# One-column state products of a retention layer, turned around: query columns stationary in four strips, states moving

## The edit

The eight updated states of a head become moving operands of 256 columns, and the query column becomes the last of 32 stationary columns. Four sample rows write to four partition strips of 32 of bank 7, the next four to the other half of the bank; only the last partition of each strip is wanted. ScalarE copies the whole bank to the buffer `OR` in SBUF, TensorE turns it by four 128x128 transposes back into bank 7, and ScalarE takes the 16 wanted columns. All eight products of a head now stand behind block 4 of the projection, the transposes behind the projection.

```diff
--- before.py
+++ after.py
@@ -227,6 +227,7 @@
         GS2 = region("odd", "GS2", 3, T, at=at_km)
         FV = region("odd", "FV", 4, T, at=at_sc)
         V3 = region("odd", "V3", 2, EV, dt=F32R, at=at_sc + 4 * T)
+        OR = SQ[:, 4:8, :].rearrange("p k t -> p (k t)")[:, 0:4 * EV].rearrange("p (h n) -> p h n", h=2)
         OD = SQ[:, 0:4, :].rearrange("p (u a) t -> p u a t", u=2)
         OQ = SQ[:, 4:8, :].rearrange("p (u a) t -> p u a t", u=2)
 
@@ -624,7 +625,7 @@
                                ST[h % 4].rearrange("p (b e) -> p b e", e=EV)).then_inc(s_sto[h % 4], 16)
                 if h + 4 < H:
                     pool.wait_ge(s_sto[h % 4], 16)
-                    pool.wait_ge(s_os, h + 1)
+                    pool.wait_ge(s_os, 2 * h + 1)
                     state_in(h + 4)
             for h in range(H):
                 pool.wait_ge(s_rpe, h + 1)
@@ -983,22 +984,28 @@
                                   V3[0:96, h % 2, :], start=True, stop=True)
                     last.then_inc(s_out, 1)
 
-            def sample_outputs(h, first, n):
-
-                if first == 0:
-                    pe.wait_ge(s_new, 4 * (h + 1))
-                    if h >= 1:
-                        pe.wait_ge(s_ose, h)
-                for i in range(first, first + n):
-                    j, b = i // NS, i % NS
-                    last = mm(PB[7][:, i:i + 1], ST[h % 4][:, b * EV + j * P:b * EV + (j + 1) * P],
-                              QT[:, h, SEQ + b:SEQ + b + 1], start=True, stop=True)
-                if first + n == 2 * NS:
-                    last.then_inc(s_os, 1)
+            def sample_rows(h):
+
+                pe.wait_ge(s_new, 4 * (h + 1))
+                if h >= 1:
+                    pe.wait_ge(s_ose, 2 * h)
+                for r in range(2):
+                    for i in range(4):
+                        at = SEQ + 4 * r + i
+                        last = mm(PB[7][32 * i:32 * i + 32, r * EV:(r + 1) * EV], QT[:, h, at - 31:at + 1],
+                                  ST[h % 4][:, (4 * r + i) * EV:(4 * r + i + 1) * EV], start=True, stop=True)
+                last.then_inc(s_os, 1)
+
+            def sample_turn(h):
+
+                pe.wait_ge(s_ose, 2 * h + 1)
+                for n in range(4):
+                    last = turn(PB[7][:, n * P:(n + 1) * P], OR[:, h % 2, n * P:(n + 1) * P], ident)
+                last.then_inc(s_os, 1)
 
             def samples_beside(h):
 
-                return lambda k: sample_outputs(h, 4 * (k - 4), 4) if k >= 4 else None
+                return lambda k: sample_rows(h) if k == 4 else None
 
             def gate_group(n, beside=None):
 
@@ -1026,6 +1033,8 @@
                 else:
                     outer(c - 3, (3,))
                     gate_group(min(2 * (c - H), 3), samples_beside(c - 3))
+                if c >= 3:
+                    sample_turn(c - 3)
                 if c == 0:
                     pe.wait_ge(s_rot, 2 * H)
                     for h in range(H):
@@ -1038,7 +1047,7 @@
                 if c == H:
                     gate_group(1)
             pe.wait_ge(s_rve, 2 * H)
-            pe.wait_ge(s_ose, H)
+            pe.wait_ge(s_ose, 2 * H)
 
             def scores(h):
 
@@ -1413,12 +1422,31 @@
                     act.wait_ge(s_y, n - 6)
                 func(gate_tile(n), gate_bank(n), ACT.Silu).then_inc(s_gs, 1)
 
+            def rows_out_of(h):
+
+                act.wait_ge(s_os, 2 * h + 1)
+                func(OR[:, h % 2, :], PB[7][:, :], ACT.Copy).then_inc(s_ose, 1)
+
+            def columns_of(h):
+
+                act.wait_ge(s_os, 2 * h + 2)
+                func(OS[:, h, :].rearrange("p (j r i) -> p j r i", j=2, r=2),
+                     PB[7][:, :].rearrange("p (r j i w) -> p j r i w", r=2, j=2, i=4)[:, :, :, :, 31], ACT.Copy)\
+                    .then_inc(s_ose, 1)
+
             for c in range(H + 3):
                 if c < H:
                     for j in range(2):
                         n = 2 * c + j
                         act.wait_ge(s_rv, n + 1)
                         func(FV[:, n % 4, :], PB[n % 2][:, 0:T], ACT.Copy).then_inc(s_rvf, 1)
+                        if c >= 3 and j == 0:
+                            rows_out_of(c - 3)
+                    if c >= 3:
+                        columns_of(c - 3)
+                elif c == H:
+                    rows_out_of(c - 3)
+                    columns_of(c - 3)
                 if c == 0:
                     act.wait_ge(s_zero, 5)
                     act.wait_ge(s_ks, 1)
@@ -1435,10 +1463,9 @@
                     prepare(C_ODD + 19)
                 elif c == H + 2:
                     gate(2)
-                if c >= 3:
-                    h = c - 3
-                    act.wait_ge(s_os, h + 1)
-                    func(OS[:, h, :], PB[7][:, 0:2 * NS], ACT.Copy).then_inc(s_ose, 1)
+                if c > H:
+                    rows_out_of(c - 3)
+                    columns_of(c - 3)
 
             kdecay = const_("kdecay")
 
```

## The computation

```python
new_state = exp(log_g * c) * state + einsum('bmhd,mh,bmhe->bhde', kf, k_decay, vf)
# for a sample row (c = 1) the output is its query times its updated state:
#   o[b, h, e] = sum_d q[b, h, d] * new_state[b, h, d, e]     d = 0..127, e = 0..255
...
o = group_norm(o);  y = (silu(g) * o) @ w_out
```

## The kernel as it stood

| what | us |
|---|---|
| time, median of 3 runs (1754.13 to 1758.82) | 1756.2 |
| span of the profiled execution | 1749.0 |
| TensorE matmuls busy in it | 1675.1 (96%) |
| weight loads busy | 1439.4 (82%) |
| VectorE / ScalarE busy | 1288.3 / 1051.9 |
| sample products at L994, first to last start | 504.6 to 594.3 |

### One profiled run, no edit

How to read it: one execution, slowest core, us unless ns; L and a number is a source line. 1 busy time by engine, 2 the same in 40 slices (tenths; PEclk the granted TensorE clock), 3 DMA queues, 4 the chain that set the end, 5 groups by cost and what they waited for, 6 DMA issues and landing times.

```text
span 1749.0 us, 24335 instructions
## 1 busy us (share of the span) xinstructions
PE 1675.1 (96%) x9312; PEld 1439.4 (82%) x9312; DVE 1288.3 (74%) x1102; ACT 1051.9 (60%) x918; POOL 80.9 (5%) x95
## 2 busy tenths in 40 slices
PE   4999999998999999879999999999999999999998
PEld 4967989998999988758878878788788788788785
DVE  3877255445965377568888888888888888888888
ACT  4544244434342365347787777877877877877774
POOL 2023000000001000010000000000000000000200
PEclk9989799999998899979999999999999999999999
DMA  7534169746567324669999999999999999999993
GB/s 253 188 118 126 49 216 349 241 159 204 169 218 254 110 90 137 230 222 380 338 373 392 351 381 374 349 389 369 348 397 363 358 389 359 364 384 350 377 394 147
DMA packets 237511, 492.19 MB, mean 281 GB/s; under 512 B 8750, under 2 KB 66354, under 8 KB 237185
## 3 DMA queue, kind: packets, MB, share of 16 engines
q1 hardware_dynamic: 227944, 457.08, 72.9%
q0 software_dynamic: 9504, 34.24, 6.0%
HBM read 463.82 MB, written 27.95 MB: 281 GB/s over the span
## 4 chain that ended last, share of the span: by engine, by line
PE 87%; ACT 5%; DVE 4%; issue 1%; DMA 1%; POOL 0%; ACTq 0%; SPq 0%; DVEq 0%
PE bank L664 26%; PE bank L665 25%; PE bank L666 25%; PE bank L994 2%; PE bank L1186 1%; PE bank L931 1%; DMA ring<-in_w_in_even 1%; DVE WL L1629 1%; PE bank L806 1%; ACT WH L1525 1%; ACT WH L1242 1%; PE bank L982 1%; ACT L1525 1%; PE bank L1155 1%; DVE WL L1606 1%
## 5 line engine op out<-in xcount | busy, mean ns | idle before, releaser
L1629 DVE TENSOR_TENSOR WL<-moe_MORE,WH 128x2048 fp32r<-128x2048 f32 x192 | 439.4, 2291 | 87.3 <-ACT WH L1525 85.6
L1525 ACT ACTIVATE WH<-moe_MORE 128x2048 fp32r<-128x2048 f32 x192 | 368.0, 1920 | 153.9 <-PE bank L666 153.9
L1629 DVE TENSOR_TENSOR WL<-ring,WH 128x2048 fp32r<-128x2048 f32 x144 | 329.2, 2291 | 59.6 <-ACT WH L1525 59.6
L664 PE MATMUL bank<-WH,moe_XEH 128*128 128x512 f32 x896 | 360.3, 402 | 3.0 <-DVE moe_XEL L2002 2.2
L665 PE MATMUL bank<-WL,moe_XEH 128*128 128x512 f32 x896 | 354.6, 396 | 0.0
L666 PE MATMUL bank<-WH,moe_XEL 128*128 128x512 f32 x896 | 354.6, 396 | 0.0
L1525 ACT ACTIVATE WH<-ring 128x2048 fp32r<-128x2048 f32 x144 | 276.1, 1920 | 89.6 <-PE bank L666 89.6
L664 PE MATMUL bank<-HH,WH 128*128 128x264 f32 x960 | 283.0, 295 | 17.1 <-DVE HL L1655 8.1
L1606 DVE TENSOR_TENSOR WL<-ring,WH 128x2048 fp32r<-128x2048 f32 x80 | 181.0, 2263 | 135.6 <-ACT WH L1242 135.6
L665 PE MATMUL bank<-HL,WH 128*128 128x264 f32 x960 | 277.2, 289 | 0.0
L666 PE MATMUL bank<-HH,WL 128*128 128x264 f32 x960 | 276.9, 288 | 0.0
(11 more groups left out here) (334 smaller groups left out, 1852.5 us busy)
## 6 DMA issues: line engine op xcount, KB each, us to landing
moe_MORE<-in_moe_w_gate SPq DMA_DIRECT2D x72, 1024.0 KB, 6.1
moe_MORE<-in_moe_w_up SPq DMA_DIRECT2D x72, 1024.0 KB, 6.4
ring<-in_moe_w_down SPq DMA_DIRECT2D x64, 1024.0 KB, 6.5
moe_MORE<-in_moe_w_down SPq DMA_DIRECT2D x48, 1024.0 KB, 6.2
ring<-in_moe_w_gate SPq DMA_DIRECT2D x40, 1024.0 KB, 5.4
ring<-in_moe_w_up SPq DMA_DIRECT2D x40, 1024.0 KB, 6.9
ring<-in_w_in_odd SPq DMA_DIRECT2D x24, 1024.0 KB, 5.2
ring<-in_ffn_w_gate SPq DMA_DIRECT2D x11, 1024.0 KB, 7.6
```

What stands on the lines that cost most here:

```text
L664: mm(out, lh, rh, start=start, stop=False)
L1525: func(WH[:, q % WRING, :], chunk(q), ACT.Copy).then_inc(s_hi, 1)
L1629: V.tensor_tensor(WL[:, q % WRING, :], chunk(q), full(WH[:, q % WRING, :]), ALU.subtract)\
```

## Measured

The edit saved 1.3% of the run time.

The changed kernel takes 1731.63 us, median of 4 runs (1730.33 to 1735.9), beside 1756.74 us (4 runs) for the kernel before. The medians lie 25.1 us apart; the ratio of the runs, 0.9873 with a 95% interval of 0.9854 to 0.9893, makes the gain about 22 us (19 to 26). The profiled executions differ by only 14.8 us in span (1749.0 and 1734.2), because the one after reached the changed stretch later: the eight turns of the sample keys, which open it, stand at 485.2 us before and at 492.0 us after. The code ahead of them is the same, and in the six kernels profiled here they stand anywhere between these two times. From there to the first product of scores, which closes it, it is 595.0 - 485.2 = 109.8 us before and 580.8 - 492.0 = 88.8 us after. This stretch is 21.0 us shorter; what follows takes 1154.0 us before and 1153.4 us after.

What follows compares the result with a forecast made beforehand. TensorE was taken to bound the changed stretch. Strip overlap 8 us plus clock 4 us minus new waits 2 us gave 10 us, from 1756.2 to 1746 us, range 1735 to 1757 us.

Steps and rivals of the forecast that it cites:

- the overlap of the strips: Products in neighbouring strips: second pass overlaps next one's first, 16 passes shrink to some 9 slots, 1.9 us; saves 8 us.
- the clock term: Granted clock of 0.54 and 0.66 in two stretches with one-column products partly recovers with longer streams, gaining about 4 us.
- TensorE bounds the stretch, so its queue's gain is the kernel's: From 530 to 540 us TensorE is always busy, VectorE half; what TensorE's queue gains or loses moves the end.
- Cost of the passes one after another: Per head, 3.4 us removed; 3.4 us of passes and about 0.5 us of transposes added; strictly in order loses 4 us.
- New waits: Transposes wait for ScalarE's 0.58 us bank copy, mostly covered, but not behind the last gates: about 2 us lost.
- DMA pressed by shorter turns: DMA, 0.88 busy at 283 GB/s, is pressed by shorter turns; effect taken as small.

## Looking back

### Why the prediction was right in direction and too small

The main cause of the gain of about 22 us is twofold: the products' time on TensorE fell by 1.9 us a head because four strips of the array work at once, 15 us in all, and the granted clock came back because no product moves a single column any more, 10.6 us; a new wait for ScalarE, and the lower clock behind it, took 5 us back. The changed stretch, from the turns of the sample keys to the first product of scores, is 21.0 us shorter (109.8 to 88.8 us). The step of the prediction that failed is the overlap of the strips, which it put at half of what it was worth; the clock term was too small as well.

- **TensorE bounds the stretch, so its queue's gain is the kernel's: right.** TensorE is busy for 10.00 of 10 us from 500 to 550 us before and after, and the 1.90 us taken from its queue in each of the 8 heads stand in the total.

- **Cost of the passes one after another: right.** The prediction had the change lose 0.5 us a head if nothing overlapped. With all products of a head written to one strip, the 16 passes took 3.57 us, and a head 11.65 us instead of 10.99 us, a loss of 0.66 us. One term was read a little low: a group of eight old passes cost 0.89 us and not 0.85, since the matmul behind it took 0.23 us on the chain instead of 0.12 to 0.13.

- **Overlap of the strips: right in kind, the term mis-sized.** The step that failed is the assumption that the second pass of one product overlaps only the first pass of the next, which gave 9 slots of 0.215 us, 1.9 us, and a saving of 1.0 us a head. It rested on no row: the kernel before has no two passes in different strips. Measured: 16 passes in 1.00 us, 1 / 0.215 = 4.7 slots. With four strips they are 3.57 / 1.00 = 3.57 times as fast as with one, so on average more than three of them ran at once. Saved were 1.9 us a head, 15 us instead of 8. The Trainium skill, "TensorEngine Tiling (Array Packing)", section Theoretical Speedup, gives up to 4 times for a small dimension of at most 32; the trace agrees with 3.57. The Trainium skill, "TensorEngine Tiling (Array Packing)", section Key Properties, says that a change of the tiling mode drains TensorE. No run here separates such a drain: the block's first pass starts 0.21 us after its predecessor instead of 0.12 us, and the first matmul behind the block takes 0.32 us on the chain, but behind the old products, which used the whole array, it already took 0.23 us.

- **The clock: right in kind, the term mis-sized.** The prediction put about 4 us on it. With 32 columns moving through the old products instead of one, at the same 10.99 us a head where the clock is full, the stretch was 10.6 us shorter and the kernel took 1741.69 instead of 1755.57 us (the median of all 13 runs of the kernel before). The mean clock over the stretch rose from 0.88 to 0.98; the changed kernel has 0.94. The clock has two levels, 1.2 and 2.4 GHz, so what is missing to 1.00, times the length, is an estimate of the time lost: 0.12 x 109.8 = 13 us before, 2 us with 32 columns, 5 us after the change, all of that behind two pauses. The 13 us were to be had from the trace of the kernel before, as the most that could come back; the prediction looked at two low stretches of 10 us and took back only a part. How much would come back the trace of the kernel before could not say.

- **New waits: right in kind, the term mis-sized.** The prediction named the place, ScalarE late behind the last gates, and gave it 2 us. TensorE waited 2.14 us there, but behind the pause it ran at the lower clock from 571 to 578 us, which the prediction had not counted. With that copy moved ahead of the gates the kernel took 1726.99 us instead of 1731.63 us, and the stretch 5.0 us less.

- **DMA pressed by shorter turns: right to call it small.** The DMA share rose from at most 0.93 in a stretch of 10 us to 1.02, at 340 GB/s from 520 to 530 us, and TensorE was busy for 10.00 of these 10 us.

- **The sum.** The prediction's 8 + 4 - 2 = 10 us became 15.4 + 10.6 - 5.0 = 21.0 us. Each term is the difference of two kernels that ran: the stretch went from 109.8 to 99.2 us with 32 moving columns, to 83.8 us with strips and the early copy (8 heads of 1.9 us, at the same mean clock of 0.98), and back to 88.8 us with the late copy of the change as made. With the strips' products all in one strip it was 104.5 us, so that the new order alone, without overlap, loses 5.3 us and the overlap gains 20.7 us. Both large terms were taken at about half of what they were, so their errors added up, and 1731.63 us lies under the range from 1735 us. That the place of the products matters was not claimed, and for the one-column products it does not: with all of a head's in one block the kernel's ratio to the kernel before was 0.9995 (0.9982 to 1.0008).

### What to carry to other kernels

Products with one moving column cost twice here: eight passes took as long with one column as with 32 (0.79 and 0.81 us), and among them the clock fell, and stayed low after a pause, although TensorE showed as busy. Turning them so that the long operand moves and the small one stays in a 32-column strip, four strips in turn, took 1.00 us and 0.44 us of transposes where the old order took 4 x 0.79 us, and even a wider, mostly unused moving operand alone was worth 10.6 us. When a busy engine's clock reads below 1.00, sum what is missing over the whole stretch before sizing a change; it is the most that can come back. Ahead of a return trip through another engine, look at what that engine has queued in front of the copy: one late copy cost 5.0 us, 2.1 us of it waiting and the rest at the lower clock behind the wait.

### What the runs showed of the hardware

- Float32 products in two passes overlap across column strips nearly fully: 16 passes of 256 columns took 1.00 us in four strips and 3.57 us in one. The Trainium skill, "TensorE: Matmul & The Clock Gate", part Packing small matmuls, section Measured speedup vs the span model, lists 2.38 times for three column tiles; four gave 3.57 here. How the passes interleave stays open: the records read here give the 16 passes as one.
- Moving 32 columns instead of one cost next to nothing: 0.81 against 0.79 us for eight passes with 128x128 weights.
- With one-column products among the projections the granted clock fell although TensorE was busy for 10.00 of 10 us: to 0.85 and 0.83 in two stretches with the products in groups of four, to 0.74 with all of a head's in one block. With products that move 32 or 256 columns it was 1.00 from 510 to 550 us. It did not fall each time: from 520 to 540 us of the kernel before, with the same products, it was 1.00. What decides that stays open.
- After pauses of 1.65 us and 2.14 us the clock fell, too. Behind the first it was at half from 561 to 574 us with one-column products, while in the changed kernel, whose pause ended at 553.7 us, the stretch from 550 us has 0.83 and the next one 1.00. After a pause of 0.48 us it was at half until 588.2 us with one-column products; after the same pause with 32 columns, and after 0.47 us in the changed kernel with the early copy, it stayed at 1.00.
